# Half of the modulation's products move from the RWKV recurrence to the closing stage of the state-space part, and both stages get a new order

### Which function is being tuned?

```python
mod = jax.nn.silu(c) @ lp['w_ada'] + lp['b_ada']           # 9 conditions x 6144
sh1, sc1, gt1, sh2, sc2, gt2 = jnp.split(mod, 6, axis=-1)
xn = _rmsnorm(x, lp['norm1_g']) * (1 + sc1[:, None]) + sh1[:, None]
proj = xn @ lp['w_in']
o_a, wkvT = _rwkv7(p_rw, ...)                              # the recurrence
o_b, convT, ssmT = _mamba2(p_ssm, ...)                     # scan; y * silu(z); group norm
merged = g[..., :D_MODEL] * (o_a @ lp['w_pa']) + g[..., D_MODEL:] * (o_b @ lp['w_pb'])
x = x + gt1[:, None] * (merged @ lp['w_out'])
xn2 = _rmsnorm(x, lp['norm2_g']) * (1 + sc2[:, None]) + sh2[:, None]
x = x + gt2[:, None] * _peer(xn2, ...)
fm = jax.nn.silu(c) @ w_ada_f + b_ada_f                    # 9 conditions x 2048
shf, scf = jnp.split(fm, 2, axis=-1)
y = _rmsnorm(x, final_g) * (1 + scf[:, None]) + shf[:, None]
```

### What was edited?

Chunks 0 to 7 of the 16 stay in the recurrence, one beside the first of the two chunks of each round; chunks 8 to 15 are multiplied in the closing stage, with the weights stationary, loaded into the first six tiles of z as these come free. The scan and the closing stage get another order of several steps.

The recurrence:

```diff
+ADA_EARLY = NCH // 2
+ADA_LATE = NCH - ADA_EARLY
...
-                        pe.wait_ge(s_wa[h], 16 * r + 16)
-                        for _ in range(COL_TILES):
-                            next(rest)
+                        if h == 0:
+                            pe.wait_ge(s_wa[r % 2], 16 * (r // 2) + 16)
+                            since(pe, DS, "mod", r - 1)
+                            for _ in range(COL_TILES):
+                                next(rest)
...
-                        at(AS, f"row_{h}")
-                        for m in range(ADA_STEP):
+                        if h == 0:
+                            at(AS, "row")
+                            for m in range(ADA_STEP):
```

The scan, its load queue and TensorE:

```diff
+                for i in range(4):
+                    load_z(k, sp, z, i)
                 for c in range(2, NSC):
...
-                        load_z(k, sp, z, 2 * (c - 2))
-                        load_z(k, sp, z, 2 * (c - 2) + 1)
+                        load_z(k, sp, z, c + 2)
...
-                    if c == LAST:
-                        head_sums(0)
-                        centered(1)
+                    if c == LAST - 1:
+                        centered(0)
...
                     if c == LAST:
-                        centered(0)
+                        head_sums(0)
+                        centered(1)
                     back(c)
```

The closing stage, its buffers, load queue, TensorE and the end of VectorE's list:

```diff
+        wa = [z[:, ADA_STEP * i:ADA_STEP * i + ADA_STEP, 0:KC * P].rearrange("p m (a c) -> p m a c", a=KC) for i in range(2)]
+        mod_ps = ps_ce3[:, 2, 0:ADA_LATE * ADA_STEP * NCOND].rearrange("p (m c) -> p m c", c=NCOND)
...
+                def load_ada(j):
+                    if j < 2:
+                        sp.wait_ge(s_gp, ADA_STEP * (j + 1))
+                    else:
+                        sp.wait_ge(s_ada, j - 1)
+                    src = io["w_ada_rest"][ADA_EARLY + j].rearrange("p a (m c) -> p m a c", m=ADA_STEP)
+                    for m in range(ADA_STEP):
+                        sp.dma_start(wa[j % 2][:, m], src[:, m]).then_inc(s_wa[j % 2], 16)
+
+                load_ada(0)
                 load_gates(2)
                 load_gates(3)
+                load_ada(1)
+                load_ada(2)
                 for s0 in range(0, NSEQ, 2):
+                    for j in (s0 + 3, s0 + 4):
+                        if j < ADA_LATE:
+                            load_ada(j)
...
+                def modulation(j):
+                    if j == 0:
+                        pe.wait_ge(s_cp, 2)
+                    pe.wait_ge(s_wa[j % 2], 16 * ADA_STEP * (j // 2 + 1))
+                    for m in range(ADA_STEP):
+                        for a in range(KC):
+                            mm = nc.tensor.matmul(mod_ps[:, ADA_STEP * j + m, :], wa[j % 2][:, m, a, :], k.cT[:, a, 0:NCOND],
+                                                  start=a == 0, stop=a == KC - 1)
+                    mm.then_inc(s_ada, 1)
...
                 states(0)
+                modulation(0)
                 group_sums(1, 0)
                 states(1)
                 group_sums(1, 1)
                 spread("rw3", (s_norm, 3))
                 samples_sums()
+                modulation(1)
                 states(2)
                 spread("so0", (s_norm, 4))
+                modulation(2)
                 states(3)
-                states(4)
                 spread("so1", (s_n, GT))
-                states(5)
-                states(6)
-                states(7)
+                modulation(3)
+                for s in range(4, NSEQ):
+                    states(s)
+                    modulation(s)
...
+                dve.wait_ge(s_ada, ADA_LATE)
+                v.tensor_tensor(k.mod[:, late, :], mod_ps, bc(k.par[:, late].unsqueeze(2), [P, ADA_LATE * ADA_STEP, NCOND]),
+                                ALU.add).then_inc(s_mod, 1)
+                dve.wait_ge(s_mod, 1)
+                scale_gain(k, SCF, "final_g").then_inc(s_mod, 1)
```

More of the change, by code:

```diff
@@ L1324, in phase_rw_prompt @@
         each = lambda steps: [f"{s}_{h}" for h in range(2) for s in steps]
-        PS = Progress(k.sem("rwc_pe_state"), *each(["rhs", "u", "row", "y", "s", "turn"]))
-        AS = Progress(k.sem("rwc_act_state"), *each(["u", "row", "y"]))
-        DS = Progress(k.sem("rwc_dve_state"), *[f"{s}_{h}" for h in range(2) for s in ("rhs", "s_add", "s", "mod")])
+        PS = Progress(k.sem("rwc_pe_state"), "rhs_0", "u_0", "row", "y_0", "s_0", "turn", "rhs_1", "u_1", "y_1", "s_1")
+        AS = Progress(k.sem("rwc_act_state"), "u_0", "row", "y_0", "u_1", "y_1")
+        DS = Progress(k.sem("rwc_dve_state"), "rhs_0", "s_add_0", "s_0", "mod", "rhs_1", "s_add_1", "s_1")
         sb = lambda n, s: ctx.enter_context(nc.sbuf_tensor(f"rwc_{n}", s, F32))
@@ L1395, in _ @@
                         ssd.load_rows(sp, 0)
-                    if c + 2 < NCH:
-                        sp.wait_ge(PS.sem, PS.done(f"row_{h}", r))
-                        load_ada(c + 2)
+                    if h == 0 and r + 2 < ADA_EARLY:
+                        sp.wait_ge(PS.sem, PS.done("row", r))
+                        load_ada(r + 2)
                     if c + 4 < NCH:
@@ L1427, in state_part @@
                         x = in5[(2 * r + h) % 4]
-                        rest = (nc.tensor.matmul(rowp[col_tile(q), :], cond[:, j + q, :], wa[h][:, j + q, :],
+                        rest = (nc.tensor.matmul(rowp[col_tile(q), :], cond[:, j + q, :], wa[r % 2][:, j + q, :],
                                                  start=j == 0, stop=j == KC - COL_TILES)
@@ L1448, in state_part @@
                         mm.then_inc(*PS.inc(f"u_{h}"))
-                        pe.wait_ge(s_wa[h], 16 * r + 16)
[L1450 to L1453, removed]
-                        for _ in range(COL_TILES):
-                            next(rest)
+                        if h == 0:
[3 more added lines that the diff above has]
+                                next(rest)
                         yield
-                        for mm in rest:
-                            pass
-                        mm.then_inc(*PS.inc(f"row_{h}"))
+                        if h == 0:
+                            for mm in rest:
+                                pass
+                            mm.then_inc(*PS.inc("row"))
                         yield
@@ L1477, in state_part @@
                         mm.then_inc(*PS.inc(f"s_{h}"))
-                        at(AS, f"row_{h}")
-                        for m in range(ADA_STEP):
-                            mm = nc.tensor.matmul(modp[:, m, :], row[:, m * P:(m + 1) * P], fold[:, 0:NCOND],
-                                                  start=True, stop=True)
-                        mm.then_inc(*PS.inc(f"turn_{h}"))
+                        if h == 0:
+                            at(AS, "row")
+                            for m in range(ADA_STEP):
+                                mm = nc.tensor.matmul(modp[:, m, :], row[:, m * P:(m + 1) * P], fold[:, 0:NCOND],
+                                                      start=True, stop=True)
+                            mm.then_inc(*PS.inc("turn"))
                         yield
@@ L1489, in matrix_part @@
                         since(pe, AS, "y_1", r - 2)
-                        since(pe, DS, "mod_1", r - 2)
+                        since(pe, DS, "s_1", r - 2)
                         since(pe, AC, f"mx{LEVELS - 1}_1", r - 1)
@@ L1497, in sample_matrix_part @@
                     since(pe, AS, "y_1", R - 2)
-                    since(pe, DS, "mod_1", R - 2)
+                    since(pe, DS, "s_1", R - 2)
                     since(pe, AC, f"mx{LEVELS - 1}_1", R - 1)
@@ L1518, in sample_state_part @@
                     mm.then_inc(*bs.PE.inc("u_0"))
-                    pe.wait_ge(DS.sem, DS.done("mod_1", R - 1))
+                    pe.wait_ge(DS.sem, DS.done("mod", R - 1))
                     for p_, rows in heads:
@@ L1560, in state_part @@
                             yield
-                        at(PS, f"row_{h}")
-                        nc.scalar.activation(row[:, :], rowp, ACT.Copy).then_inc(*AS.inc(f"row_{h}"))
-                        if h:
+                        if h == 0:
+                            at(PS, "row")
+                            nc.scalar.activation(row[:, :], rowp, ACT.Copy).then_inc(*AS.inc("row"))
+                        else:
                             yield
@@ L1607, in state_part @@
                                         ALU.mult).then_inc(*DS.inc(f"s_{h}"))
[L1608 to L1611, removed]
                         if h == 0:
+                            at(PS, "turn")
+                            tiles = slice(r * ADA_STEP + ADA_FIRST, (r + 1) * ADA_STEP + ADA_FIRST)
+                            v.tensor_tensor(k.mod[:, tiles, :], modp, bc(k.par[:, tiles].unsqueeze(2), [P, ADA_STEP, NCOND]),
+                                            ALU.add).then_inc(*DS.inc("mod"))
                             yield
@@ L1629, in sample_state_part @@
```

(71 more changed lines are left out.)

### What did one profiled run look like?

The page is one execution under the profiler, slowest core; times in us unless marked ns, Lnnn a source line. Parts: engine busy times, 40 slices in busy tenths (PEclk is TensorE's granted clock), DMA queues, the critical chain, the costliest instruction groups (busy, mean ns, idle before and its releaser), DMA issues. The chain is left out here.

```text
span 4198.6 us, 82810 instructions
## 1 busy us (share of the span) xinstructions
PE 4018.3 (96%) x30898; PEld 3667.8 (87%) x30898; DVE 3174.6 (76%) x6289; ACT 1437.1 (34%) x2558; POOL 1310.5 (31%) x1014
## 2 busy tenths in 40 slices
PE   8999998998789999999999998999999999999998
PEld 5998887886559889888888878999999999999997
DVE  5721434554862288887889888999999999999998
ACT  4212222222742232333378872222222222222223
POOL 4333231000121100344433324344344344444341
PEclk9999999998889999999999999999999999999999
DMA  6765675675733311344446669999999999999995
GB/s 223 223 200 195 201 234 205 228 257 146 209 130 95 131 51 37 111 143 143 143 153 207 221 227 332 302 300 302 302 301 298 303 298 301 303 298 301 303 300 190
DMA packets 532628, 928.46 MB, mean 221 GB/s; under 512 B 286896, under 2 KB 355248, under 8 KB 524864
## 3 DMA queue, kind: packets, MB, share of 16 engines
q1 hardware_dynamic: 396560, 549.91, 40.9%
q0 software_dynamic: 81056, 346.96, 24.7%
q10 hardware_dynamic: 54816, 28.85, 2.4%
HBM read 786.05 MB, written 206.30 MB: 236 GB/s over the span
## 5 line engine op out<-in xcount | busy, mean ns | idle before, releaser
L3745 POOL DMA_INDIRECT ex_rows<-expert_rows,ex_here x512 | 589.1, 1151 | 951.6 <-DVE acc_tok L3985 853.8
L3985 DVE SCALAR_TENSOR_TENSOR acc_tok<-ex_rows,ex_wsp,acc_tok 128x1024 f32<-128x1024 f32 x512 | 634.4, 1281 | 0.0
L3000 PE MATMUL ex_psa<-x_dense_high,eg_u_high 128*128 128x288 f32 x2048 | 604.2, 295 | 7.2 <-DVEq L4099 6.2
L3000 PE MATMUL ex_psa<-x_dense_low,eg_u_high 128*128 128x288 f32 x2048 | 604.3, 295 | 0.0
L3000 PE MATMUL ex_psa<-x_dense_high,eg_u_low 128*128 128x288 f32 x2048 | 604.0, 295 | 0.0
L3099 POOL TENSOR_TENSOR eg_u_low<-eg_u,eg_u_high 128x1024 fp32r<-128x1024 f32 x130 | 315.7, 2428 | 743.6 <-ACT eg_u_high L3093 743.6
L3864 ACT ACTIVATE ex_w<-ex_psa 128x288 f32<-128x288 f32 x256 | 105.4, 412 | 1056.6 <-PE ex_psa L3000 1044.1
L3777 PE MATMUL ex_pso<-ex_w_high,ex_v_high 128*128 128x288 f32 x2048 | 442.3, 298 | 17.7 <-DVE acc L3967 16.1
L3777 PE MATMUL ex_pso<-ex_w_high,ex_v_low 128*128 128x288 f32 x2048 | 440.4, 297 | 0.0
L3777 PE MATMUL ex_pso<-ex_w_low,ex_v_high 128*128 128x288 f32 x2048 | 439.0, 296 | 0.0
L3967 DVE TENSOR_TENSOR acc<-ex_pso,acc 128x576 f32<-128x576 f32 x512 | 374.6, 752 | 44.7 <-PE ex_pso L3777 44.5
(11 more groups left out here) (580 smaller groups left out, 8804.4 us busy)
## 6 DMA issues: line engine op xcount, KB each, us to landing
eg_u<-in_u SPq DMA_DIRECT2D x256, 512.0 KB, 3.7
expert_rows<-in_v SPq DMA_DIRECT2D x128, 512.0 KB, 7.0
ex_v<-in_v SPq DMA_DIRECT2D x128, 512.0 KB
weights<-wt_stage SPq DMA_DIRECT2D x36, 1024.0 KB, 4.9
ex_g<-weights SPq DMA_DIRECT2D x128, 288.0 KB
expert_rows<-eg_act SPq DMA_DIRECT2D x256, 128.0 KB, 1.7
proj<-in_out POOLq DMA_DIRECT2D x50, 548.5 KB, 6.2
in_w<-in_w_in SPq DMA_DIRECT2D x50, 512.0 KB, 5.1
```

What stands on the lines that cost most here:

```text
L3000: yield nc.tensor.matmul(out[:, 0:b - a], w[:, kc, :], half[:, kc, a:b], start=n == 0, stop=n == len(passes) - 1)
L3745: pool.indirect_dma_start(rows[i][:, :], None, table, index(here[par][:, t, j:j + 1]), element_offset=ROW_RUNS[t][0]).then_inc(s_row[i], 16)
L3985: v.scalar_tensor_tensor(out=acc_tok[:, t, :], in0=rows[i][:, at:at + D], scalar=wsp[:, i:i + 1], in1=acc_tok[:, t, :], op0=ALU.mult, op1= ...
```

### How fast was the old version?

| | us |
|---|---|
| time, median of 3 | 4194.27 (4191.27 to 4197.98) |
| the profiled execution | 4200.19, span 4198.6 |
| recurrence, first to last modulation product | 742.0 to 995.4 |
| scan, first and last instruction of VectorE | 1028.3 and 1138.6 |
| VectorE's wait for TensorE ahead of the scan's last outputs | 6.71 |
| closing stage, first and last instruction of VectorE | 1139.3 and 1215.5 |
| closing stage, VectorE ends the gating of the samples' output; the samples' states follow on TensorE | 1167.8 |
| VectorE's wait for TensorE ahead of the third pair's norm | 4.39 |
| first instruction of VectorE in the merge | 1217.9 |
| TensorE busy in the span | 4018.3 (96%) |
| VectorE busy in the span | 3174.6 (76%) |

### What happened to the run time?

Run time went up by 0.74%.

The changed kernel took 4226.78 us, median of four runs (4217.96 to 4229.58), against 4196.12 us (4191.27 to 4202.37) of the kernel before: a ratio of 1.0074, 95% interval 1.006 to 1.0087, so 31 us or 0.7% slower. The profiled execution is the fastest of the four, 4217.96 us with a span of 4216.3 us, so the trace shows less of the loss than the medians do.

What follows compares the result with a forecast made beforehand. The prediction took TensorE to set the pace in the recurrence and no engine to be full in the closing stage. It summed 4194 - 17 + 22 - 3 = 4196 us, took 3 us off for the clock: 4193 us, range 4177 to 4209.

Steps and rivals of the forecast that it cites:

- 5.8 us a chunk: Closing stage: TensorE's predicted time for one late chunk's 48 records, about 0.117 us for each further record, 46 us in all.
- the clock as a gain: Whole kernel: a TensorE kept busy should see the lower clock less, so the likeliest time was set 3 us lower.
- way to the slower side: Closing stage: late products' weight loads run at the lower clock, the stage grows by 37 us, the kernel takes 4208 us.
- Saving in the recurrence: Recurrence: removing eight of sixteen modulation products frees 21.6 us of TensorE; 17 us credited because neighbours overlap.
- The transfers as second limit: Closing stage: weight loads into two buffers end the last product near 1230 us, 14 us late.
- The orders: Scan and closing stage: new orders shorten VectorE's waits for TensorE; 3 us credited, as early z loads can delay the scan's.
- closing stage's term: Closing stage: 46 us of added products, partly absorbed by TensorE's idle and waiting time, leave it about 22 us longer.

### Why was the prediction wrong?

**The main cause.** The 31 us are TensorE's time in the closing stage, where it worked on the moved products mostly at half its clock. These eight chunks (24 matmuls each, every one with a 128x128 weight and nine columns, 48 records in the profile) took 73.4 us, the last four 10.41 us each at a granted clock of 0.50, and TensorE was busy without a gap from 1144 us on. With the same weight loads but 126 instead of nine columns streamed behind each, the clock stayed at 1.00 from 1150 to 1195 us, a chunk took 5.52 us there, the closing stage 102.0 instead of 134.2 us, and the kernel 4192.0 instead of 4226.78 us, which is the time of the kernel before (4194.25 us beside it).

**What fell before the clock did.** The run of weight loads with nine columns behind each is busy by the profile's count and streams little. The clock had averaged 0.90 over the stage's first 38 us, with shorter pieces of other work among it, 0.65 over the next 34 us and 0.50 from 1190 us on, where only states (2.1 us) stand between chunks (10.4 us). In the kernel before the same shape stands in the recurrence, six records at a time between other matmuls, at a mean clock of 0.96, and costs little, 13.5 us for 96 records. In this trace TensorE had no idle gap from 1144 to 1227 us and the clock fell all the same, in the midst of a chunk. The Trainium skill ("TensorE: Matmul & The Clock Gate", section "HAM oscillation — how this bites in real kernels") puts the rule as having no long idle gaps; by it the clock would have stayed up, and a chunk would have cost about the 5.5 us of the run with wide streams. It cost 10.41 us; the measurement decides, so the absence of idle time isn't enough.

**The step that failed: 5.8 us a chunk, and the clock as a gain.** The prediction priced a late chunk at 117 ns a record from groups run at 0.96, 46 us in all, and took 3 us off since "an engine kept busy should see the lower clock less". The price was right at full clock (115 ns a record and 46.4 us in all in the run with wide streams), and the rest of the term was near: with the clock held up the stage grew by 102.0 - 78.7 = 23.3 us, where 22 us were forecast. But the changed kernel's clock averaged 0.65 and then 0.53 over the last 96 us of the stage, and it paid 73.4 us. The prediction did name weight loads at the lower clock as its way to the slower side, but gave it 37 us of stage, for which it showed no working, and 4208 us. That sum still took off the 3 us for a clock kept up (without them it is 4211 us), and the stage grew by 55.5 us. On the load's time, a record came every 115 ns at a clock of 1.00 and every 217 ns at 0.50. The Trainium skill ("TensorE: Matmul & The Clock Gate", section "LDWEIGHTS (loading the stationary operand)") makes a load's time in ns the number of columns over 1.2, an estimate of 107 ns for 128 columns; the spacing of the records is near it at full clock and twice it at half clock, while a load's own record, which overlaps its neighbours, lasts 192 ns in the run with wide streams.

**Saving in the recurrence: right way, somewhat small.** Of 21.6 us of TensorE's time for eight products, 17 us were credited, for overlap with neighbours. The stage became 21.9 us shorter, about the whole of it. In the other three kernels with the eight chunks moved or cut it took 298.6, 301.8 and 304.5 us, 20.4 to 14.5 us less than before, so between executions this figure moves by some microseconds, and 17 is within them.

**The transfers as second limit: near in size, not seen in the changed kernel.** Forecast was an end 14 us late from loads into two buffers. With seven eighths of the late products left out and every transfer kept, the stage was 90.2 us, 13.7 us above that with the new orders and no late product; but only 9.3 us of TensorE's time there were waits for the weights, and the products that were left took another 9.4, so that the two figures are so close is in part luck. In the changed kernel TensorE never waited for them.

**The orders: 3 us credited, 7.7 us measured alone** in one trace (5.6 in the scan, 2.1 in the closing stage); the kernel with them alone took 4190.26 us, 4 us below the kernel before, ratio 0.9987.

**The sum.** By stage -21.9 - 7.1 + 55.5 = +26.5 us in the trace, against -17 + 22 - 3 for recurrence, closing stage and orders and another -3 for the clock, -1 in all; only the closing stage's term is off by more than the others can make good.

### What carries over to other kernels?

Before moving matmuls into a stage with "idle" TensorE, look at what streams behind each weight load: here a long run of 128x128 weight loads with nine columns each read as 100% busy while the granted clock fell to 0.50, and the other matmuls slowed with it (a state from 1.13 to 2.08 us). Read the clock beside the busy share, and take prices from rows at either level. Of two forms of one product, the one that streams the large operand behind small weights cost 2.3 to 4.2 us of TensorE a chunk here, turning included, the other 7.3 to 10.4 us. And transfers need room too: sixteen chunks' loads were spread over 255 us in the recurrence before, the late eight were issued within some 70 us in the closing stage where the products were cheap, and TensorE then waited 9.3 to 9.9 us for them.

### What did the runs show of the hardware that was not expected?

Streaming more made TensorE faster: 48 records with 126 columns each took 5.52 us where 48 with nine columns and the same weights took 10.41 us, since the granted clock was 1.00 and 0.50. And a granted clock of 0.50 stood for 37 us, from 1190 to 1227 us, with no idle time on TensorE at all.
